# Query blocks in token order: a stationary operand that is read with stride 1, 4 or 16

## The chip, the cores and the metric

The kernel runs on one core of a Trainium2 chip. The metric is the device time of one execution in microseconds (us). Before the change the median of three runs is 3264.48 us (3257.29 to 3268.2).

## The reference

One layer of a hybrid decoder for 2048 tokens of width 1024, in float32. A normalised input is multiplied by one wide matrix, and the columns of the product feed three mixers (a state-space scan, a dilated attention, a short convolution), whose outputs are gated, merged and projected. What matters here is the attention: 8 heads of width 64, and three groups of queries over the same keys and values.

```
ATTN_PATTERNS = ((128, 1), (512, 4), (2048, 16))     # window, dilation
# query t attends to keys t, t-d, t-2d, ..., t-window
length = s // dilation
def residues(t):   # tokens of one residue modulo the dilation stand together
    return t.reshape(bsz, length, dilation, h, dh).transpose(0, 2, 1, 3, 4)
qb = residues(q) in blocks of 128;  kb, vb = this block of residues and the one before it
scores = einsum("brnqhd,brnkhd->brnhqk", qb, kb) * 64 ** -0.5, then a band mask
p = exp(scores - max);  o = p @ v / sum(p);  lse = max + log(sum(p))
```

With dilation r the sequence falls into r residues, and a block is 128 queries of one residue: tokens r apart. The outputs of the three groups are mixed by a softmax over their lse.

## The kernel before

The kernel is a row of stages, each a block in which every engine has its own list of instructions and waits for the others on semaphores. The order of the work is written out by hand.

**The projection stage** (`projection_stage`, line 88) forms the product transposed: a block of 128 columns of the wide matrix gives a PSUM tile of 128 channels x 2048 tokens (`acc`, two slots in turn). Each float32 operand is split into an upper and a lower float32r part, and `span_of` (line 277) issues three matmuls of 512 tokens per chunk (lines 281 to 283). ScalarE and VectorE take a finished slot while TensorE fills the other. The queries are twelve such tiles, four per group, each of two heads. ScalarE copies the upper part to `stage` (line 409), VectorE subtracts it from `acc` and leaves the lower part in `work` (line 526). Both instructions read `acc` through a view that puts the tokens of one residue together, so the tile is written in residue order. ScalarE's queue stores both parts to `d["qs"]`, where for one head 64 rows of the upper part stand above 64 rows of the lower.

**The attention stage** (`attention_stage`, line 961) goes through four pairs of heads (`PAIRS`, a loop), and in each through 48 steps: two heads (`sl`), three groups (`g`), eight pairs of blocks (`b`). A whole query tile (128 partitions, both parts, x 2048 tokens) is loaded to `q_s[:, g]`, and the keys of the head stand, twice below each other and split in an upper and a lower part, in `k_hi` and `k_lo`, in token order. `strided(ap, g)` (line 1013) is the view of one residue of a tile in token order; `blocks[g]` lists the residue and block number of each of the 16 blocks. TensorE does for a step: `score` (line 1140), for each of two blocks a matmul with the 128 queries as the stationary operand and 128 or 256 keys as the moving one, against `k_hi` and then `k_lo` (line 1155); `turn` (line 1159), transposes of the exponentiated scores of two steps earlier; `output` (line 1169), the matmuls with the values of four steps earlier, 65 columns wide (line 1179). A first block of a residue has no block before it and takes 128 keys: 1 block of 16 in group 0, 4 in group 1, all 16 in group 2. VectorE masks the scores and takes their maximum (line 1238), ScalarE exponentiates them (line 1207), and both take transposed tiles out of PSUM. At the head of each pair TensorE transposes the values (line 1137): there the stationary operand is the block of `v_t`, read through the same `strided` view, for the three groups in turn, 16 blocks each. SyncE's queue brings the next queries when the scores of their group are done (line 1066).

Of the kernel before, what the change touches and what calls it, by code (L numbers as in the profile page):

```python
# [17 lines left out]
F32R = mybir.dt.float32r  # L18
ALU = mybir.AluOpType
ACT = mybir.ActivationFunctionType  # L20

P = 128
# [9 lines left out]
SLOTS, PATTERNS = 8, ((128, 1), (512, 4), (2048, 16))  # L32
# [55 lines left out]
def projection_stage(nc, w, d, h, wt, v, ident, eps):  # L88
# [16 lines left out]
    with ExitStack() as stack:  # L105
        s = Scope(nc, stack)
        cleared, cleared_sems = s.cleared_sem, lambda name, n: [s.cleared_sem(f"{name}{i}") for i in range(n)]
        raw, w_hi, w_lo, work = wt["raw"], wt["w_hi"], wt["w_lo"], wt["work"]
        stage = s.sb("p_stage", [P, 2, SEQ])
# [6 lines left out]
        acc = s.ps("p_acc", [P, 2, SEQ])  # L116
# [28 lines left out]
        q_hi_made = cleared("p_q_hi_r")  # L145
# [13 lines left out]
        with nc.Block() as block:  # L159
# [167 lines left out]
            def _(act):  # L327
# [62 lines left out]
                with act.Fori(0, pairs["xbc"]) as i:  # L390
                    for k in range(2):
                        slot, use = 1 - k, base["xbc"] + i + k
# [4 lines left out]
                        act.dma_start(d["xbc"][bass.ds(2 * i + k, 1)].rearrange("o p t -> p (o t)"), stage[:, slot]  # L397
                                      ).then_inc(stored[slot], 16)

                for g, (_, r) in enumerate(PATTERNS):  # L400
                    with act.Fori(0, pairs["q0"]) as i:
                        for k in range(2):
                            slot, use, n = 1 - k, base[f"q{g}"] + i + k, 2 * g + i
                            to = d["qs"][bass.ds(4 * g + 2 * i + k, 1)]
                            act.wait_ge(acc_made[slot], use + 2)
                            if g == 0:
                                act.wait_ge(stored[slot], 16 * (base["q0"] + k) + 16)
                            act.wait_ge(hi_stored[slot], 32 * n + 32)
                            act.activation(stage[:, slot].bitcast(F32R).rearrange("p (r m) -> p r m", r=r),
                                           acc[:, slot].rearrange("p (m r) -> p r m", r=r), ACT.Copy  # L410
                                           ).then_inc(q_hi_made, 1)
                            act.wait_ge(q_hi_made, 2 * n + k + 1)
                            for sl in range(2):
                                act.dma_start(to[0, sl, :HDIM], stage[sl * HDIM:(sl + 1) * HDIM, slot]
                                              ).then_inc(hi_stored[slot], 16)
                            act.wait_ge(acc_taken[slot], use + 2)
                            for sl in range(2):
                                act.dma_start(to[0, sl, HDIM:], work[sl * HDIM:(sl + 1) * HDIM, slot]
                                              ).then_inc(lo_stored[slot], 16)
# [21 lines left out]
                for third in range(3):  # L441
                    n = pairs["gates"] // 3
                    at = base["gates"] + third * n
# [20 lines left out]
            def _(dve):  # L464
# [38 lines left out]
                with dve.Fori(0, pairs["xbc"]) as i:  # L503
                    for k in range(2):
                        slot, use, b = 1 - k, base["xbc"] + i + k, 2 * i + k
                        n = 4 * b
# [4 lines left out]
                        for tap in range(3):  # L511
# [3 lines left out]
                                                           cw[:, bass.ds(b, 1), tap], work[:, k, back:], ALU.mult,  # L515
                                                           ALU.add)
                            ins.then_inc(conv_step if tap < 2 else acc_taken[slot], 1)
                for g, (_, r) in enumerate(PATTERNS):
                    with dve.Fori(0, pairs["q0"]) as i:
                        for k in range(2):  # L520
                            slot, use, n = 1 - k, base[f"q{g}"] + i + k, 2 * g + i
                            if g == 0:
                                dve.wait_ge(conv_taken, 2 * 2 * pairs["xbc"] // 2 + 2)
                            dve.wait_ge(lo_stored[slot], 32 * n + 32)
                            dve.wait_ge(q_hi_made, 2 * n + k + 1)
                            dve.tensor_tensor(work[:, slot].bitcast(F32R).rearrange("p (r m) -> p r m", r=r),
                                              acc[:, slot].rearrange("p (m r) -> p r m", r=r),
                                              stage[:, slot].rearrange("p (r m) -> p r m", r=r), ALU.subtract
                                              ).then_inc(acc_taken[slot], 1)
                with dve.Fori(0, SC // P) as f:  # L530
                    use = base["sc"] + 2 * f
# [429 lines left out]
def attention_stage(nc, w, d, ident, raw, y_lo):  # L961
# [17 lines left out]
    with ExitStack() as stack:  # L979
        s = Scope(nc, stack)  # L980
        q_s = s.sb("a_q", [P, 3, SEQ], F32R)
# [28 lines left out]
        def width(g, b):  # L1010
            return (1 if blocks[g][b][1] == 0 else 2) * P

        def strided(ap, g):
            return ap.rearrange("p (m r) -> p r m", r=dil[g])
# [38 lines left out]
        with nc.Block() as block:  # L1053
# [70 lines left out]
            @block.tensor  # L1124
            def _(pe):
                pe.sem_inc(s_made, NS)
                pe.sem_inc(p_turned, 4)
                pe.sem_inc(o_made, 4)
                pe.wait_ge(ones_made, 1)
                with pe.Fori(0, PAIRS) as i:  # L1130
                    pe.wait_ge(v_loaded, 16 * i + 16)
                    for n in range(NV):
                        g = n // 4
                        pe.wait_ge(t_taken[n % 2], TURNS * i + n // 2 + 1)
                        for b in range(4):
                            r, m = blocks[g][n % 4 * 4 + b]
                            last = pe.transpose(ps_t[:, n % 4, b], strided(v_t[:], g)[:, r, m * P:(m + 1) * P], ident[:])
                        last.then_inc(v_turned, 1)

                    def score(j):  # L1140
                        g, sl, b = steps[j]
                        if b == 0:
                            pe.wait_ge(q_loaded[g], 32 * i + 16 * sl + 16)
                            if g == 0:
                                pe.wait_ge(k_made, 2 * i + sl + 2)
                        pe.wait_ge(masked, NS * i + j + 1)
                        bank = ps_s[:, j % 2].rearrange("p e k -> p (e k)")
                        for e in range(2):

                            at = (b + e) * P  # L1150
                            r, m = blocks[g][b + e]
                            n = width(g, b + e)
                            for k, first in ((k_hi, True), (k_lo, False)):
                                keys = strided(k[:, sl], g)[:, r, (m + 1) * P - n:(m + 1) * P]
                                last = pe.matmul(bank[:, (e + 1) * 2 * P - n:(e + 1) * 2 * P], q_s[:, g, at:at + P], keys,  # L1155
                                                 start=first, stop=not first)
                        last.then_inc(s_made, 1)

                    def turn(j):
                        g, sl, b = steps[j]  # L1160
                        pe.wait_ge(exped, NS * i + j + 5)
                        pe.wait_ge(t_taken[j % 2], TURNS * i + (NV + j) // 2 + 1)
                        for e in range(2):
                            for h in range(2 - width(g, b + e) // P, 2):
                                last = pe.transpose(ps_t[:, (NV + j) % 4, 2 * e + h], probs[:, j % 4, e, h * P:(h + 1) * P],
                                                    ident[:])
                        last.then_inc(p_turned, 1)

                    def output(j):
                        g, sl, b = steps[j]  # L1170
                        if j == 0:
                            pe.wait_ge(t_taken[1], TURNS * i + NV // 2 + 2)
                        pe.wait_ge(t_taken[j % 2], TURNS * i + (NV + j) // 2 + 3)
                        if j % 2 == 0:
                            pe.wait_ge(o_taken, 24 * i + j // 2 + 1)
                        for e in range(2):
                            first = 2 - width(g, b + e) // P
                            for h in range(first, 2):
                                last = pe.matmul(ps_o[:, j // 2 % 2, (b + e) % 4, :OUT_W], probs_t[:, j % 4, 2 * e + h],  # L1179
                                                 v_tok[:, g, b + e - 1 + h, sl * OUT_W:(sl + 1) * OUT_W],  # L1180
                                                 start=h == first, stop=h == 1)
                        last.then_inc(o_made, 1)

                    for j in range(NS + 4):
                        if j < NS:
                            score(j)
                        if 2 <= j < NS + 2:
                            turn(j - 2)
                        if j >= 4:
                            output(j - 4)  # L1190
# [695 lines left out]
```

## Time and profile before

| | |
|---|---|
| median of three runs | 3264.48 us |
| lowest and highest | 3257.29 and 3268.2 us |
| the profiled execution | 3256.7 us |
| its span | 3255.0 us |
| granted TensorE clock, mean | 0.982 |
| projection of the queries | about 620 to 880 us of the span |
| attention | about 2257 to 2626 us of the span |

The span runs from the first to the last instruction of the profile. PE is TensorE's matmuls, PEld its weight loads (which overlap the matmuls), DVE VectorE, ACT ScalarE, POOL GpSimd, SP SyncE. A record of a matmul is longer than the distance between two, as matmuls are pipelined: for the pace of TensorE one reads the distance from start to start. L1155 is line 1155 of the kernel; `a_q` is the tile `q_s`, `a_khi` and `a_klo` the keys, `a_pss` the scores in PSUM, `a_v` the values, `p_acc` the tile `acc`.

### The profile page before, as it was taken

How to read it: one execution, taken by the hardware profiler on the slowest of the kernel's cores; microseconds unless marked ns; L12 is line 12 of the kernel's file. 1: busy time of each engine (PE TensorE's matmuls, PEld its weight loads, DVE VectorE, ACT ScalarE, POOL GpSimd, SP SyncE). 2: the span in 40 equal slices, each digit the busy share in tenths (PEclk: the TensorE clock that was granted, in tenths of full speed). 3: DMA queues.
4: the chain of work that ended last, by engine and by line, in shares of the span. 5: the costliest groups of instructions: out<-in, count | busy, mean ns of one | idle time of the engine just before them, and what ended most of it. 6: DMA issues, size and time to landing. Idle time of an engine off the chain costs nothing. (4 is left out here: it accounts for less than half of the span.)

```text
span 3255.0 us, 42118 instructions
## 1 busy us (share of the span) xinstructions
PE 3087.3 (95%) x15420; PEld 2598.0 (80%) x15420; DVE 1072.2 (33%) x1821; ACT 859.7 (26%) x1459; POOL 750.5 (23%) x406
## 2 busy tenths in 40 slices
PE   6999999999999999999999999998899968989798
PEld 5888888888888888888887888887898856778687
DVE  6003434201000011110002544544565567762333
ACT  5110000000000000000113455554566642332232
POOL 7111111111111111112233353451111034421000
PEclk9999999999999999999999999999999989999999
DMA  5121222334421210112324344444544457775543
GB/s 156 61 74 64 75 73 77 87 113 129 116 71 64 77 35 23 39 39 92 97 91 130 106 129 111 117 132 163 149 121 139 143 179 234 237 243 143 173 137 116
DMA packets 333307, 370.78 MB, mean 114 GB/s; under 512 B 22832, under 2 KB 283952, under 8 KB 319664
## 3 DMA queue, kind: packets, MB, share of 16 engines
q1 hardware_dynamic: 314864, 270.51, 28.7%
q10 hardware_dynamic: 16080, 91.23, 8.1%
q0 software_dynamic: 2304, 8.39, 0.7%
q8 instruction: 20, 0.33, 0.0%
q14 instruction: 39, 0.32, 0.0%
HBM read 234.43 MB, written 135.66 MB: 114 GB/s over the span
## 5 line engine op out<-in xcount | busy, mean ns | idle before, releaser
L281 PE MATMUL p_acc<-h,w_hi 128*128 128x512 f32 x2464 | 968.9, 393 | 3.5 <-DVE h L482 3.4
L283 PE MATMUL p_acc<-h,w_lo 128*128 128x512 f32 x2464 | 964.7, 392 | 0.0
L282 PE MATMUL p_acc<-h,w_hi 128*128 128x512 f32 x2464 | 958.8, 389 | 0.0
L283 PEld LDWEIGHTS p_acc<-h,w_lo 128*128 128x128 f32 x2464 | 462.7, 188 | 104.5
L282 PEld LDWEIGHTS p_acc<-h,w_hi 128*128 128x128 f32 x2464 | 462.9, 188 | 101.3
L281 PEld LDWEIGHTS p_acc<-h,w_hi 128*128 128x128 f32 x2464 | 463.1, 188 | 99.8 <-DVE h L482 4.8
L242 POOL CAST w_hi<-raw 128x1024 fp32r<-128x1024 f32 x88 | 91.6, 1041 | 1349.9 <-PE p_acc L283 1344.5
L1556 PE MATMUL b_acc<-b_yhi,b_whi 128*128 128x512 f32 x512 | 206.0, 402 | 44.5 <-DVE b_ylo_ssd L1647 26.5
L244 POOL TENSOR_TENSOR w_lo<-raw,w_hi 128x1024 fp32r<-128x1024 f32 x88 | 212.1, 2410 | 7.0
L379 ACT ACTIVATE p_stage<-p_acc 128x1024 f32<-128x1024 f32 (+1 forms) x45 | 64.2, 1427 | 554.0 <-PE p_acc L283 554.0
L1558 PE MATMUL b_acc<-b_yhi,b_wlo 128*128 128x512 f32 x512 | 203.1, 397 | 0.0
L1207 ACT ACTIVATE a_probs<-a_scores,a_att 128x256 f32<-128x256 f32 (+1 forms) x384 | 155.6, 454 | 101.2 <-DVE a_att L1238 99.0
L509 DVE TENSOR_SCALAR work<-p_acc,p_cw,p_cb 128x2048 f32<-128x2048 f32 x16 | 38.6, 2410 | 383.9 <-PE p_acc L283 383.9
L1238 DVE CUSTOM_DVE_ANT_0 a_scores<-a_pss,a_band 128x256 f32<-128x256 f32 (+1 forms) x384 | 125.1, 363 | 115.9 <-PE a_pss L1155 113.4
L765 PE MATMUL s_acc<-h,w_hi 128*128 128x512 f32 x384 | 162.5, 423 | 0.0
L1179 PE MATMUL a_pso<-a_vt,a_probst 128*128 128x65 f32 x1200 | 156.1, 269 | 0.0
L1556 PEld LDWEIGHTS b_acc<-b_yhi,b_whi 128*128 128x128 f32 x512 | 98.7, 193 | 70.3 <-issue 36.1
L767 PE MATMUL s_acc<-h,w_lo 128*128 128x512 f32 x384 | 150.4, 392 | 0.0
L1179 PEld LDWEIGHTS a_pso<-a_vt,a_probst 128*128 128x128 f32 x1200 | 149.8, 193 | 0.3
L766 PE MATMUL s_acc<-h,w_hi 128*128 128x512 f32 x384 | 149.7, 390 | 0.0
L535 DVE TENSOR_TENSOR work<-p_acc,work 128x2048 f32<-128x2048 f32 x4 | 9.2, 2293 | 417.4 <-PE p_acc L283 417.4
L1432 POOL TENSOR_TENSOR b_wlo<-b_raw,b_whi 128x2048 fp32r<-128x2048 f32 (+2 forms) x20 | 82.1, 4103 | 231.1 <-ACT b_whi L1466 231.1
(196 smaller groups left out, 4208.2 us busy)
## 6 DMA issues: line engine op xcount, KB each, us to landing
raw<-w_in SPq DMA_DIRECT2D x113, 512.0 KB, 4.2
a_q<-s_qs SPq DMA_DIRECT2D x27, 1024.0 KB, 5.7
b_gate<-s_gates SPq DMA_DIRECT2D x48, 512.0 KB, 7.1
s_xbc<-p_stage ACTq DMA_DIRECT2D x16, 1024.0 KB, 3.9
work<-s_xbc SPq DMA_DIRECT2D x16, 1024.0 KB, 6.9
b_att<-s_att SPq DMA_DIRECT2D x24, 528.0 KB, 5.7
s_qs<-p_stage ACTq DMA_DIRECT2D x24, 512.0 KB, 5.5
s_qs<-work ACTq DMA_DIRECT2D x24, 512.0 KB, 8.2
```

Of the source, the lines that this page charges most:

```text
L244: pool.tensor_tensor(w_lo[:, slot], raw[:, slot], w_hi[:, slot], ALU.subtract).then_inc(w_made[slot], 1)
L281: pe.matmul(to, w_hi[:, slot, c], h_hi, start=c == 0, stop=False)
L282: pe.matmul(to, w_hi[:, slot, c], h_lo, start=False, stop=False)
L283: last = pe.matmul(to, w_lo[:, slot, c], h_hi, start=False, stop=c == KC - 1)
L765: pe.matmul(acc_tiled, w_hi[:, slot, b], hi, start=b == 0, stop=False)
L766: pe.matmul(acc_tiled, w_hi[:, slot, b], lo, start=False, stop=False)
L767: last = pe.matmul(acc_tiled, w_lo[:, slot, b], hi, start=False, stop=b == KC - 1)
L1179: last = pe.matmul(ps_o[:, j // 2 % 2, (b + e) % 4, :OUT_W], probs_t[:, j % 4, 2 * e + h], v_tok[:, g, b + e - 1 + h, sl * OUT_W:(sl + 1) ...
L1207: last = act.activation(probs[:, j % 4, e, 2 * P - n:], scores[:, j % 4, e, 2 * P - n:], ACT.Exp, bias=att[:, g, b + e, 2 * OUT_W + sl:2 * ...
L1238: last = dve.tensor_tensor_reduce(out=scores[:, j % 4, e, 2 * P - n:], in0=ps_s[:, j % 2, e, 2 * P - n:], in1=keys[:, 2 * P - n:], scale=- ...
L1556: pe.matmul(to, w_hi[:, k, c], y_hi[:, c, span], start=c == at, stop=False)
L1558: last = pe.matmul(to, w_lo[:, k, c], y_hi[:, c, span], start=False, stop=c == at + n - 1)
```

## The change

The queries are stored in token order: ScalarE's copy and VectorE's subtraction lose their views. The score matmuls then take the 128 queries of a block out of the tile through the `strided` view, with stride 1, 4 or 16 elements in groups 0, 1 and 2. All else, the stores and the loads among it, is as before.

```diff
@@ projection_stage, ScalarE
-                for g, (_, r) in enumerate(PATTERNS):
+                for g in range(3):
 ...
-                            act.activation(stage[:, slot].bitcast(F32R).rearrange("p (r m) -> p r m", r=r),
-                                           acc[:, slot].rearrange("p (m r) -> p r m", r=r), ACT.Copy
-                                           ).then_inc(q_hi_made, 1)
+                            act.activation(stage[:, slot].bitcast(F32R), acc[:, slot], ACT.Copy).then_inc(q_hi_made, 1)
@@ projection_stage, VectorE
-                            dve.tensor_tensor(work[:, slot].bitcast(F32R).rearrange("p (r m) -> p r m", r=r),
-                                              acc[:, slot].rearrange("p (m r) -> p r m", r=r),
-                                              stage[:, slot].rearrange("p (r m) -> p r m", r=r), ALU.subtract
+                            dve.tensor_tensor(work[:, slot].bitcast(F32R), acc[:, slot], stage[:, slot], ALU.subtract
                                               ).then_inc(acc_taken[slot], 1)
@@ attention_stage, TensorE, score
-                            at = (b + e) * P
                             r, m = blocks[g][b + e]
                             n = width(g, b + e)
+                            queries = strided(q_s[:, g], g)[:, r, m * P:(m + 1) * P]
                             for k, first in ((k_hi, True), (k_lo, False)):
                                 keys = strided(k[:, sl], g)[:, r, (m + 1) * P - n:(m + 1) * P]
-                                last = pe.matmul(bank[:, (e + 1) * 2 * P - n:(e + 1) * 2 * P], q_s[:, g, at:at + P], keys,
+                                last = pe.matmul(bank[:, (e + 1) * 2 * P - n:(e + 1) * 2 * P], queries, keys,
                                                  start=first, stop=not first)
```

## Rows read from the trace of the kernel before

**Rows 1.** The page: busy time, share of the span and instructions of each engine.

```profile
PE 3087.3 (95%) x15420; PEld 2598.0 (80%) x15420; DVE 1072.2 (33%) x1821; ACT 859.7 (26%) x1459; POOL 750.5 (23%) x406
```

**Rows 2.** Busy by stretches: us, PE, PEld, DVE, ACT, POOL, clock, DMA share, GB/s. Groups 1, 2.

```profile
2375.88:2392.15 16.27, 16.27 (x123) 15.41 (x123) 9.05 (x40) 10.47 (x22) 4.55 (x1) 1.00 0.18 64
2392.15:2402.63 10.48, 10.48 (x97) 10.48 (x97) 6.55 (x39) 7.19 (x20) 0.00 (x0) 1.00 0.29 101
```

**Rows 3.** Waits of the attention stage: us in total, times, longest.

```profile
DVE a_scores L1238 <- PE a_pss L1155: 113.4, 128, 8.2
...
PE a_pss L1155 <- DVE a_att L1238: 1.7, 4, 0.4
```

**Rows 4.** Lines 409 and 526: durations min/median/max in ns, first and last start.

```profile
L409 ACT ACTIVATE p_stage<-p_acc x12: 1881/1882/1885, 619.9 to 861.1; 128x2048 fp32r<-128x2048 f32 x12
...
L526 DVE TENSOR_TENSOR work<-p_acc,p_stage x12: 2292/2292/2292, 621.8 to 863.0; 128x2048 fp32r<-128x2048 f32 x12
```

**Rows 5.** ScalarE's timeline: start, duration, instruction, idle before it, its releaser.

```profile
663.77 1.88 ACT L409 ACTIVATE p_stage<-p_acc 128x2048 fp32r<-128x2048 f32 x1 [20.13 <-PE p_acc L283]
...
707.65 1.89 ACT L409 ACTIVATE p_stage<-p_acc 128x2048 fp32r<-128x2048 f32 x1 [20.15 <-PE p_acc L283]
...
795.38 1.89 ACT L409 ACTIVATE p_stage<-p_acc 128x2048 fp32r<-128x2048 f32 x1 [20.15 <-PE p_acc L283]
...
839.25 1.89 ACT L409 ACTIVATE p_stage<-p_acc 128x2048 fp32r<-128x2048 f32 x1 [20.15 <-PE p_acc L283]
```

**Rows 6.** Groups by shape in the attention stage: busy us, mean ns, idle before.

```profile
L1155 PE MATMUL a_pss<-a_khi,a_q 128*128 128x256 f32 x216 | 77.2, 370 | 1.7 <-DVE a_att L1238 1.7
...
L1155 PEld LDWEIGHTS a_pss<-a_khi,a_q 128*128 128x128 f32 x384 | 74.5, 194 | 2.6 <-DVE a_att L1238 2.5
...
L1155 PE MATMUL a_pss<-a_khi,a_q 128*128 128x128 f32 x168 | 49.5, 320 | 0.0
```

**Rows 7.** Line 1137 by stretches, strides 4 and 16: PE, PEld, clock, DMA.

```profile
2261.20:2264.40 3.20, 3.20 (x30) 3.20 (x29) 1.00 0.98 401
```

**Rows 8.** Loads of line 1137 with stride 1, 4 and 16: min/median/max ns.

```profile
L1137 PEld LDWEIGHTS a_pst<-ident,a_v x16: 139/141/198, 2351.3 to 2353.0; 128*128 128x128 f32 x16
...
L1137 PEld LDWEIGHTS a_pst<-ident,a_v x13: 197/213/214, 2261.0 to 2262.5; 128*128 128x128 f32 x13
...
L1137 PEld LDWEIGHTS a_pst<-ident,a_v x16: 195/196/204, 2262.6 to 2264.3; 128*128 128x128 f32 x16
```

**Rows 9.** Timeline of the same loads: first start, us to the last end.

```profile
2351.32 1.79 PEld L1137 LDWEIGHTS a_pst<-ident,a_v 128*128 128x128 f32 x16
...
2261.04 1.66 PEld L1137 LDWEIGHTS a_pst<-ident,a_v 128*128 128x128 f32 x13
...
2262.62 1.90 PEld L1137 LDWEIGHTS a_pst<-ident,a_v 128*128 128x128 f32 x16
```

**Rows 10.** Timeline in group 2, of one step.

```profile
2399.48 0.29 PE L1155 MATMUL a_pss<-a_klo,a_q 128*128 128x128 f32 x1
...
2399.59 0.29 PE L1155 MATMUL a_pss<-a_khi,a_q 128*128 128x128 f32 x1
...
2399.95 0.52 PEld L1179 LDWEIGHTS a_pso<-a_vt,a_probst 128*128 128x128 f32 x4
```

**Rows 11.** Timeline in group 1, of two steps.

```profile
2384.45 0.30 PE L1155 MATMUL a_pss<-a_klo,a_q 128*128 128x128 f32 x1
...
2384.57 0.41 PE L1155 MATMUL a_pss<-a_khi,a_q 128*128 128x256 f32 x1
...
2386.25 0.41 PE L1155 MATMUL a_pss<-a_klo,a_q 128*128 128x256 f32 x1
...
2386.48 0.41 PE L1155 MATMUL a_pss<-a_khi,a_q 128*128 128x256 f32 x1
```

**Rows 12.** Timeline in group 0, of one step.

```profile
2409.28 0.28 PE L1155 MATMUL a_pss<-a_klo,a_q 128*128 128x256 f32 x1
...
2409.40 0.28 PE L1155 MATMUL a_pss<-a_khi,a_q 128*128 128x256 f32 x1
```

More of the change, by code:

```diff
@@ L517, in _ @@
                             ins.then_inc(conv_step if tap < 2 else acc_taken[slot], 1)
-                for g, (_, r) in enumerate(PATTERNS):
+                for g in range(3):
                     with dve.Fori(0, pairs["q0"]) as i:
```

## The prediction

> **What bounds the kernel now.** The page comes first. TensorE is busy 95% of the span and nothing else passes 33% [rows 1], but a share over a whole span says nothing of the stretch that the change touches, so the next view is the busy time by stretches, cut where the attention stage goes from one group of heads to the next. The reader is to see that in the stretches of group 1 (dilation 4) and group 2 (dilation 16) TensorE is busy 100% of the time at a granted clock of 1.00, while VectorE is busy 9.05 of 16.27 us and 6.55 of 10.48 us, and ScalarE 10.47 and 7.19 [rows 2]. The waits say the same from the other side: over the stage VectorE waits 113.4 us for TensorE's scores, and the matmuls of the scores wait 1.7 us in all [rows 3]. So in this stage each nanosecond added to the spacing of TensorE's instructions is added to the end, and a nanosecond on VectorE or ScalarE is not. The stage that follows opens with its weights and takes what attention wrote; nothing in it starts earlier because attention is late, so I carry a change of the stage to the end one for one.
>
> **The projection's part.** Two instructions per 128-row block of queries lose their strided view: ScalarE's copy out of PSUM, and VectorE's subtraction. Each runs 12 times, 4 with r = 1, 4 with r = 4, 4 with r = 16. The copy takes 1881 to 1885 ns over all 12 and the subtraction 2292 ns in each of the 12 [rows 4]. The four with r = 1 are already exactly what all twelve become, so the gain is under 8 x 4 ns, and it lies beside TensorE, for which each copy has waited some 20 us [rows 5]. Could the strided reads of PSUM hold TensorE up, so that it would gain? A pair of products takes 707.65 - 663.77 = 43.88 us from copy to copy where r is 1, and 839.25 - 795.38 = 43.87 us where r is 16 [rows 5]. No. Gain: 0. The stores and loads of the queries move the same rows of 2048 contiguous elements: 0.
>
> **The attention's part.** Of line 1155 there are 384 weight loads for the upper part of the keys and as many for the lower, 768 in all, and each reads queries [rows 6]. The 256 of group 0 keep stride 1. The 256 of group 1 go from stride 1 to stride 4 (16 bytes), the 256 of group 2 to stride 16 (64 bytes). No instruction is added, no wait, no DMA. Of group 1, 192 load ahead of a matmul over 256 keys and 64 ahead of one over 128 (12 and 4 of 16 blocks, two matmuls each, eight head passes; the 216 and 168 of the rows are all three groups, for one of the two parts of the keys); all 256 of group 2 are over 128 keys.
>
> The trace of before has a strided stationary operand: the transposes of the values (line 1137) load blocks of v with the same three strides, 16 loads each, against a contiguous identity. At clock 1.00 (for strides 4 and 16 the row stands in [rows 7]) the loads come at this spacing (first start to last end, less one load, over the gaps) [rows 8, 9]:
> - stride 1: (1.79 - 0.141) / 15 = 110 ns
> - stride 4: (1.66 - 0.213) / 12 = 121 ns
> - stride 16: (1.90 - 0.196) / 15 = 114 ns
>
> So a stride costs a load 11 and 4 ns where loads follow one another. What is the spacing in the scores? From the timeline [rows 10 to 12]: between 128-key matmuls of group 2 it is 2399.59 - 2399.48 = 0.11 us; between 128-key ones of group 1 2384.57 - 2384.45 = 0.12 us; between 256-key ones of group 1 2386.48 - 2386.25 = 0.23 us; between contiguous 256-key ones of group 0 2409.40 - 2409.28 = 0.12 us. Two decimals leave some 5 ns either way; I use 112 and 118 for the first two, and the upper bound below is made without them.
>
> Term by term, with the strided load taken from the transposes:
> - group 2: 114 against 112, 2 ns x 256 = 0.5 us
> - group 1 over 128 keys: 121 against 118, 3 ns x 64 = 0.2 us
> - group 1 over 256 keys: a load of 121 ns lies whole inside a matmul that takes 230: 0. If that cover were gone it would be 192 x 121 = 23 us.
> - the first load of a step stands behind the 65-wide output matmuls, whose four loads take 0.52 us with a last one of 0.19, so 0.11 us apiece: 64 steps x 10 ns and 64 x 4 ns = 0.9 us
>
> Sum 1.6 us. Bounds: from below 0 (each load hidden as now; nothing in the change could make a load shorter, since stride 1 is the shortest of the three); from above, of this model, 256 x 11 + 256 x 4 = 3.8 us, every load paying its full difference. I take 1.5 us: these rows are the same instruction with the same strides on the same engine, the nearest that the trace has. They differ in two ways: the values are plain float32, the queries float32r; and the identity on the moving side is contiguous, the keys are not. The rivals live there.
>
> A second reading gives the same size. The moving keys of group 1 come at stride 4 and take 0.23 us for 256, those of group 0 at stride 1 take 0.12 [rows 11, 12]: a strided stream runs at 230 / 256 = 0.90 ns an element. 128 queries at that rate are 115 ns, just what the spacing already is. The doubling is real, but a 128-column load has the room for it.
>
> On this the Trainium skill, "SBUF — State Buffer", in its remark on SBUF's lines, says that a line is 16 bytes, that full bandwidth needs at least two hits per line, and that each crossing to a new line pays. Strides 4 and 16 in float32 cross a line at every element, so by that rule both are penalised alike, and the query loads with them. The doubled moving stream agrees with it; the loads of v do not double [rows 9]. Read as a doubling of every strided load it is the second rival.
>
> **Against the measured time.** The profiled execution took 3256.7 us, 1.7 around its span of 3255.0; with 1.5 it is 3258.2. The median of the runs before is 3264.5, 7.8 above the profiled one, so the forecast is 3266.
>
> **Rivals.**
> - *Longer loads on the path.* The record of a load grows from 141 to 196 ns at stride 16 and to 213 at stride 4 [rows 8], more than the spacing does. If a query load can't hide that growth behind a strided moving stream, each 128-key matmul waits for it: 256 x 55 + 64 x 72 = 18.7 us, while the 256-key ones still cover 213. Time 3283, slower. For it: the records. Against: the same growth cost the transposes 4 ns of spacing, and the query loads already show 194 ns at stride 1 [rows 6]. It decides from the point where a load's growth exceeds what the matmul ahead covers.
> - *The load's time doubles for float32r.* If a contiguous float32r load needs about 112 ns and a strided one twice that, as the moving stream has it, then 256 x (224 - 112) + 64 x (224 - 118) = 35.5 us: 3300. For it: 0.12 to 0.23 us on the moving side [rows 11, 12], and that no float32r load with a stride is in the trace. Against: the rate per element worked out above.
> - *Both strided streams share a path.* Nowhere in the trace are both operands strided. If they were served in turn, load and matmul would add: 256 x 114 + 64 x 121 + 192 x 121 = 60 us, 3325. For it: the case is untested. Against: a strided key stream beside a contiguous query load (0.11 us in group 2 [rows 10]) is no slower than a contiguous identity beside a strided load (114 ns), so either alone leaves the other untouched.
> - *Faster.* It needs TensorE to wait for the queries' evacuation, or a shorter load; [rows 4, 5] show neither. Only the scatter of runs could show it.
>
> **How the numbers follow.** A measurement of this kernel can tell 0.3% (9.8 us) from no change. Forecast (0 to 4 us) 0.75; longer loads 0.11; doubled loads 0.05; shared path 0.05; faster for a cause that I don't see 0.04. The forecast and its scatter are all within 0.3%; the three slower rivals are all beyond it, 0.21, and 0.04 faster leaves 0.75. The range: the runs before lie 7.2 below and 3.7 above their median, so the forecast alone holds 3258 to 3272, and I allow 3 us more below for a third such draw; taking in the first rival at its price carries the upper end to 3284, and what is left out (the two dearer rivals and the faster case) is 0.14.
>
> **What would show it.** In the profile after: the copy and the subtraction still 1.88 and 2.29 us; group 1's stretch 16.3 us (16.27 now) and group 2's 10.5 to 10.6 (10.48 now, 1.31 for each of its eight steps [rows 2]); the gap between 256-key matmuls of group 1 still 0.23. The first rival makes a step of group 2 about 0.22 us longer, the second and third 0.45 us; the third alone also widens the 0.23 to 0.35. The forecast is wrong if any stretch of group 1 or 2 grows by over 0.5 us, or if the median falls below 3255.

## The result: slower by about 1%

The median is 3291.69 us over five runs (3289.06 to 3298.24), against 3267.11 us over five of the kernel before: ratio 1.0085, with a 95% interval of 1.0065 to 1.0105. The time lies above the range that was given (3255 to 3284). The medians differ by 25 us and the profiled executions (3256.7 and 3291.7 us) by 35, because both kernels have executions with a mean granted TensorE clock near 0.982 and others near 0.978 that are 6 to 10 us longer, and by their times four of the five before but only two of the five after are of the longer sort. The two profiles have mean clocks of 0.982 and 0.983, so their traces can be compared with each other.

The page after, with the busy time of each engine, answers to [rows 1]. TensorE has 44 us more of matmuls and 49 more of weight loads; the other engines stay within 1.4 us:

```profile
PE 3131.4 (95%) x15420; PEld 2646.7 (80%) x15420; DVE 1070.8 (33%) x1821; ACT 859.2 (26%) x1459; POOL 750.6 (23%) x406
```

The same stretches of group 1 and group 2 in the second pair of heads (columns as in [rows 2]):

```profile
2381.59:2399.81 18.22, 18.22 (x123) 17.95 (x123) 9.05 (x40) 10.45 (x22) 4.55 (x1) 1.00 0.16 58
2399.81:2413.65 13.84, 13.84 (x97) 13.84 (x97) 6.80 (x39) 7.20 (x20) 0.00 (x0) 1.00 0.19 76
```

Group 1 went from 16.27 to 18.22 us and group 2 from 10.48 to 13.84, with the same instructions at the same clock. There are eight passes over each group: 8 x 1.95 + 8 x 3.36 = 42.5 us by these stretches. 35.0 of them reach the span. TensorE's own waits shrank: it waits 14.9 us for VectorE before the transposes of the values, where it waited 18.5, and a wait of 5.25 us for ScalarE in the first pass became 3.41. That is 5.4 us given back; the rest is a start 1.4 us earlier and small differences in the stages behind. The first pass is the exception among the eight: with that shorter wait, and with the granted clock at 0.50 for 6.8 us of it where it had been for 10.3, its group 1 takes 24.1 us where it took 24.3. Waits of the attention stage after, against 113.4 in [rows 3]; the 18.5 is the row of before under them:

```profile
DVE a_scores L1234 <- PE a_pss L1151: 153.6, 160, 6.1
...
PE a_pst L1133 <- DVE a_vt L1033: 14.9, 3, 5.1
```

```profile
PE a_pst L1137 <- DVE a_vt L1037: 18.5, 3, 6.3
```

Where the time goes is seen in the timeline of TensorE's matmuls (start, duration). First one step of group 2 after the change; [rows 10] has the same place before:

```profile
2410.60 0.44 PE L1151 MATMUL a_pss<-a_khi,a_q 128*128 128x128 f32 x1
2410.87 0.39 PE L1151 MATMUL a_pss<-a_klo,a_q 128*128 128x128 f32 x1
2411.09 0.39 PE L1151 MATMUL a_pss<-a_khi,a_q 128*128 128x128 f32 x1
2411.30 0.40 PE L1151 MATMUL a_pss<-a_klo,a_q 128*128 128x128 f32 x1
...
2412.13 0.44 PE L1151 MATMUL a_pss<-a_khi,a_q 128*128 128x128 f32 x1
```

The distance is 0.22 us (2411.09 - 2410.87) where it was 0.11. The step shown takes 2412.13 - 2410.60 = 1.53 us, and the eight of the stretch 1.73 on average, where it was 1.31: four loads a step at 0.105 each are that 0.42. Group 1, two steps, the second with its first weight loads:

```profile
2381.59 0.46 PE L1151 MATMUL a_pss<-a_khi,a_q 128*128 128x128 f32 x1
2381.87 0.42 PE L1151 MATMUL a_pss<-a_klo,a_q 128*128 128x128 f32 x1
2382.10 0.53 PE L1151 MATMUL a_pss<-a_khi,a_q 128*128 128x256 f32 x1
2382.45 0.42 PE L1151 MATMUL a_pss<-a_klo,a_q 128*128 128x256 f32 x1
...
2383.93 0.31 PEld L1151 LDWEIGHTS a_pss<-a_khi,a_q 128*128 128x128 f32 x1
2383.96 0.58 PE L1151 MATMUL a_pss<-a_khi,a_q 128*128 128x256 f32 x1
2384.14 0.33 PEld L1151 LDWEIGHTS a_pss<-a_klo,a_q 128*128 128x128 f32 x1
...
2384.35 0.42 PE L1151 MATMUL a_pss<-a_klo,a_q 128*128 128x256 f32 x1
2384.38 0.34 PEld L1151 LDWEIGHTS a_pss<-a_khi,a_q 128*128 128x128 f32 x1
2384.59 0.42 PE L1151 MATMUL a_pss<-a_khi,a_q 128*128 128x256 f32 x1
2384.83 0.42 PE L1151 MATMUL a_pss<-a_klo,a_q 128*128 128x256 f32 x1
```

Between 256-key matmuls it is 0.24 us (2384.59 - 2384.35), hardly more than the 0.23 of [rows 11]. But the first distance of the step is 0.39. The step's first load starts only 0.03 us ahead of its matmul (2383.93 and 2383.96) and the second load 0.21 us behind the first, so the second matmul stands two loads of 0.21 us behind the first load: 2384.35 - 2383.93 = 0.42. In the mixed step the loads run late too: 0.28, 0.23 and, although a 256-key matmul is ahead, 0.35. Against the same steps before, a step of two 256-key blocks grew by 0.13 us (2.25 to 2.38, medians of 31 steps at clock 1.00) and a mixed one by 0.36 (1.90 to 2.26); four of each make the 1.95.

In the projection nothing moved. ScalarE's copy and VectorE's subtraction (ns min/median/max) are as in [rows 4]:

```profile
L409 ACT ACTIVATE p_stage<-p_acc x12: 1882/1882/1885, 621.0 to 862.2; 128x2048 fp32r<-128x2048 f32 x12
...
L524 DVE TENSOR_TENSOR work<-p_acc,p_stage x12: 2291/2292/2292, 622.9 to 864.1; 128x2048 fp32r<-128x2048 f32 x12
```

### The profile page after: what moved, and what is told of

Same layout as the page of the kernel before. It is cut to its first block and busy times, and to the rows that moved or that the text cites. A ratio compares the mean times of both kernels' runs of the same rounds, so it can differ in the third digit from the quotient of the medians.

```text
span 3290.0 us, 42118 instructions
## 1 busy us (share of the span) xinstructions
PE 3131.4 (95%) x15420; PEld 2646.7 (80%) x15420; DVE 1070.8 (33%) x1821; ACT 859.2 (26%) x1459; POOL 750.6 (23%) x406
## 5 line engine op out<-in xcount | busy, mean ns | idle before, releaser
L1552 PE MATMUL b_acc<-b_yhi,b_whi 128*128 128x512 f32 x512 | 206.3, 403 | 43.5 <-DVE b_ylo_ssd L1643 24.1
L1234 DVE CUSTOM_DVE_ANT_0 a_scores<-a_pss,a_band 128x256 f32<-128x256 f32 (+1 forms) x384 | 125.2, 364 | 154.7 <-PE a_pss L1151 153.6
L1151 PE MATMUL a_pss<-a_khi,a_q 128*128 128x256 f32 (+1 forms) x384 | 155.3, 412 | 1.7 <-DVE a_att L1234 1.7
```

The source lines that it names most:

```text
L1552: pe.matmul(to, w_hi[:, k, c], y_hi[:, c, span], start=c == at, stop=False)
```

## The experiments

**Are the loads slow alone, or beside strided keys?** Two kernels read the keys flat, one with the changed queries, one with the queries of before. What they leave out is the right keys in groups 1 and 2. In both:

```diff
-                                keys = strided(k[:, sl], g)[:, r, (m + 1) * P - n:(m + 1) * P]
+                                keys = k[:, sl, (b + e + 1) * P - n:(b + e + 1) * P]
```

> The changed kernel with the keys of the scores read with stride 1 in every group (a flat block of the key tile, so the scores of groups 1 and 2 are of other keys); the queries keep strides 1, 4, 16. Theory L (a strided float32r stationary load by itself takes twice the time of a contiguous one, whatever streams beside it): the spacing in group 2 stays 0.21 to 0.22 us and its stretch 13.8 us; the 128-key spacing of group 1 falls only to about 0.21, its 256-key spacing from 0.24 to 0.21 or 0.22 (a load, not the keys, now sets it), its stretch 17 to 18 us. Rival S (the two strided streams share a path, neither is slow alone, as in the transposes of the values): spacing falls to 0.11 or 0.12 in both groups, stretches to 10.5 us (group 2) and about 13.5 us (group 1).

> The kernel before with the keys of the scores read with stride 1 in every group (scores of groups 1 and 2 are of other keys): both operands contiguous, the base line for the run above. Both theories: group 2 stays at 0.11 us and 10.5 us, since a load of 128 columns sets it; group 1 over 256 keys falls from 0.23 to 0.12 us and its stretch from 16.3 to about 13.5 us. If the moving stride were not what makes 0.23, group 1 would stay at 16.3.

The stretches of groups 1 and 2, first with strided queries, then with contiguous ones:

```profile
2388.74:2406.17 17.43, 17.43 (x124) 17.43 (x123) 9.05 (x40) 10.46 (x22) 4.55 (x1) 1.00 0.17 60
2406.17:2419.93 13.76, 13.76 (x97) 13.76 (x97) 6.82 (x39) 7.19 (x20) 0.00 (x0) 1.00 0.24 77
```

```profile
2372.19:2385.81 13.62, 13.62 (x124) 13.62 (x123) 9.04 (x40) 10.35 (x22) 4.57 (x1) 1.00 0.21 77
2385.81:2396.17 10.36, 10.36 (x97) 10.36 (x97) 6.54 (x39) 7.18 (x20) 0.00 (x0) 1.00 0.29 102
```

Contiguous keys leave group 2 at 13.76 us with strided queries and at 10.36 with contiguous ones (13.84 and 10.48 with strided keys). The load is slow whether the keys are strided or not, and the rival of the shared path falls. The 256-key spacing of group 1 with strided queries and flat keys is that of the load alone:

```profile
2391.34 0.40 PE L1151 MATMUL a_pss<-a_klo,a_q 128*128 128x256 f32 x1
2391.58 0.40 PE L1151 MATMUL a_pss<-a_khi,a_q 128*128 128x256 f32 x1
2391.81 0.40 PE L1151 MATMUL a_pss<-a_klo,a_q 128*128 128x256 f32 x1
```

0.23 to 0.24 us for 128 strided elements; the 0.21 that was expected for stride 4 was too low. The second kernel also shows that the 0.23 us of the kernel before comes from the keys' stride: with contiguous keys group 1 takes 13.62 us in place of 16.27. One execution of each took 3288.9 and 3238.5 us, against 3254.7 of the kernel before beside them.

**Why did the transposes not show it?** In the kernel before, the transposes of the values became ordinary matmuls with the identity, in halves of 64 columns, once in float32, once with `v_t` and the identity as float32r. The cut is that of the float32 kernel; the other has `ident_r` for `ident`, a float32r copy:

```diff
-                            last = pe.transpose(ps_t[:, n % 4, b], strided(v_t[:], g)[:, r, m * P:(m + 1) * P], ident[:])
+                            for half in (slice(0, HDIM), slice(HDIM, P)):
+                                last = pe.matmul(ps_t[:, n % 4, b, half], strided(v_t[:], g)[:, r, m * P:(m + 1) * P],
+                                                 ident[:, half], start=True, stop=True)
```

> The kernel before, with each transpose of a block of values replaced by two ordinary float32 matmuls of that block (stationary, stride 1, 4, 16) with the left and the right 64 columns of the identity; same result. Theory T (plain float32 loads are not slowed by a stride, the type is what matters): loads follow one another every 0.11 us at stride 1 and 0.11 to 0.12 at strides 4 and 16. Rival M (only the transposing mode is spared, an ordinary matmul's load doubles in either type): 0.11 at stride 1 and 0.21 or more at strides 4 and 16.

> As v_matmul_f32, but values and identity are float32r (the output is then rounded a little otherwise): a strided float32r load beside a contiguous moving stream of 64 columns, in a kernel where nothing else is changed. Theories L and T: 0.11 us or less at stride 1, 0.21 to 0.22 at strides 4 and 16. Rival S: 0.12 or less at all three strides, since the moving stream is contiguous.

Such a float32 matmul shows two loads in the trace (768 in all for 384 matmuls), a float32r one shows one (384). The timeline of the loads with stride 1, 4 and 16 (first start, us to the last end), float32:

```profile
2385.61 14.18 PEld L1138 LDWEIGHTS a_pst<-ident,a_v 128*128 128x128 f32 x66 [8.83 <-issue]
...
2399.45 15.45 PEld L1138 LDWEIGHTS a_pst<-ident,a_v 128*128 128x128 f32 x66
...
2414.59 13.31 PEld L1138 LDWEIGHTS a_pst<-ident,a_v 128*128 128x128 f32 x61
```

and float32r:

```profile
2358.31 3.65 PEld L1140 LDWEIGHTS a_pst<-a_identr,a_v 128*128 128x128 f32 x32
...
2366.74 6.84 PEld L1140 LDWEIGHTS a_pst<-a_identr,a_v 128*128 128x128 f32 x29 [4.77 <-DVE a_vt L1038]
...
2373.49 7.56 PEld L1140 LDWEIGHTS a_pst<-a_identr,a_v 128*128 128x128 f32 x34
```

With the prediction's working (less one load, over the gaps; the records are 334, 330 and 311 ns, and 192, 329 and 312) the spacing is 213, 233 and 217 ns in float32, and 112, 233 and 220 ns in float32r. The granted clock needs care here: it was 0.50 in all three float32 stretches and in the two strided float32r ones, so no strided load of values was seen at 1.00 in these two runs. The fair partner is a transposing load at clock 0.50. The kernel before has such loads of stride 4 (the last two of the nine are of stride 16; the record is 226 ns). The second row is the stretch they lie in:

```profile
2361.47 1.93 PEld L1137 LDWEIGHTS a_pst<-ident,a_v 128*128 128x128 f32 x9
...
2361.50:2363.00 1.50, 1.50 (x9) 1.50 (x8) 0.50 0.00 0
```

Their spacing is (1.93 - 0.226) / 8 = 213 ns, the same as that of an ordinary contiguous load at this clock. So 213 is the clock's, and the 217 and 220 of stride 16 say little alone. The 233 of stride 4 stands above it, in both types. And while the 213 of a transposing load at stride 4 falls to 121 at clock 1.00 [rows 7, 9], the 0.23 of a strided ordinary load does not fall: it is what the scores of group 1 show at 1.00, and what they show in the 6.8 us of the changed kernel's first pass at 0.50 (2292.80 - 2292.57):

```profile
2292.57 0.42 PE L1151 MATMUL a_pss<-a_klo,a_q 128*128 128x128 f32 x1
2292.80 0.53 PE L1151 MATMUL a_pss<-a_khi,a_q 128*128 128x256 f32 x1
...
2290.60:2297.40 6.80, 6.80 (x34) 6.80 (x32) 2.23 (x10) 2.70 (x7) 3.27 (x1) 0.50 0.01 2
```

The theory that the type matters falls. The rival, that only the transposing mode is spared, is what the runs show: same values, same view, same place in the program. That the moving side is also narrower (64 columns in place of 128) does not lengthen a load, since the contiguous one keeps its 112 ns. Why the transposing mode is spared, no run shows.

```profile
2366.80:2373.20 6.40, 6.40 (x28) 6.40 (x28) 0.50 0.02 5
```

This is the stretch of stride 4 in the float32r run (us, PE, PEld, clock, DMA share, GB/s); its moving stream is contiguous, so the shared path falls a second time. One execution took 3401.2 us in float32 and 3292.2 in float32r.

**Any stride, or the count of lines?** In the changed kernel the queries of group 1 were read with stride 2 and those of group 2 with stride 3:

```diff
-                            queries = strided(q_s[:, g], g)[:, r, m * P:(m + 1) * P]
+                            at = (b + e) * P
+                            x = 1 + g
+                            at = min(at, SEQ - x * P)
+                            queries = q_s[:, g, at:at + x * P].rearrange("p (m x) -> p x m", x=x)[:, 0]
```

> The changed kernel with the queries of group 1 read with stride 2 and those of group 2 with stride 3 (other queries, so the scores of both groups are not the reference's); keys as before. Theory line (a load is slowed once it takes fewer than two of its elements from one 16-byte line): stride 2 costs nothing, so group 1 is as before the change (0.12 us over 128 keys, stretch 16.3 us); stride 3 takes one or two elements per line and lies between 0.11 and 0.22 us in group 2. Rival unit (any stride but 1 costs the whole doubling): 0.21 to 0.23 us in both groups, stretches 18.2 and 13.8 us.

```profile
2376.22:2392.57 16.35, 16.35 (x123) 15.59 (x123) 9.04 (x40) 10.45 (x22) 4.55 (x1) 1.00 0.18 64
2392.57:2405.02 12.45, 12.45 (x98) 12.45 (x97) 6.80 (x39) 7.19 (x20) 0.00 (x0) 1.00 0.23 85
...
2401.19 0.35 PE L1154 MATMUL a_pss<-a_klo,a_q 128*128 128x128 f32 x1
2401.37 0.35 PE L1154 MATMUL a_pss<-a_khi,a_q 128*128 128x128 f32 x1
2401.54 0.35 PE L1154 MATMUL a_pss<-a_klo,a_q 128*128 128x128 f32 x1
```

Stride 2 leaves group 1 at 16.35 us (16.27 before); stride 3 spaces the matmuls of group 2 by (2401.54 - 2401.19) / 2 = 0.175 us, and its stretch lies between 10.48 and 13.84. The rival "any stride but 1" falls. Counted in pieces of 16 bytes, 128 float32 elements touch 96 at stride 3 and 128 at stride 4 or 16: 175 / 96 = 1.8 ns, 233 / 128 = 1.8 ns, 217 / 128 = 1.7 ns. At stride 2 it is 64 pieces, or 117 ns at 1.8, about where an unstrided load is anyway. The four strides also single out 16 bytes: by pieces of 8 bytes stride 2 would cost as much as stride 4, and by pieces of 32 bytes stride 16 would cost twice as much as stride 4. The Trainium skill, "SBUF — State Buffer", section "Specifications (TRN2)", states lines of 16 bytes with at least two hits in each for full bandwidth; the ordinary loads at these four strides agree with it, the boundary at two included. The transposing loads (121 and 114 ns at strides 4 and 16) do not show it. The one execution took 3264.3 us.

**Do the two groups add up?** The change for one group alone, the other as before; both engines' views and the matmuls' choice by group:

```diff
+                    r = r if g not in (1,) else 1          # (2,) in the other kernel; ScalarE and VectorE
...
+                            queries = (strided(q_s[:, g], g)[:, r, m * P:(m + 1) * P] if g in (1,) else
+                                       q_s[:, g, (b + e) * P:(b + e + 1) * P])
```

> The change made for group 1 alone (queries stored in token order and read with stride 4); groups 0 and 2 as in the kernel before. Theory L (each strided float32r load takes 0.23 us in group 1, whatever streams beside it; group 2 untouched): group 1's stretch 18.2 us as after the change (16.27 before), group 2's 10.5 us; seven or eight such stretches make about 14 to 16 us, ratio 1.004 to 1.005. Rival (the two groups interact, for instance by queries that arrive at other times): a sum of this run and the next that differs from the whole change by over 6 us.

> The change made for group 2 alone (stride 16); groups 0 and 1 as before. Theory L: group 2's stretch 13.84 us as after the change (10.48 before), group 1's 16.27; about 24 to 27 us, ratio 1.007 to 1.008. Together with the run for group 1 it should give the whole change, +25 to +35 us.

Group 1 alone: median 3280.45 us, ratio 1.0053 (1.0033 to 1.0072), about the 1.004 to 1.005 expected. Group 2 alone: 3277.84 us, ratio 1.0037 (1.0020 to 1.0053), less than the 1.007 expected. The stretches are as forecast, 18.23 and 10.47 us in the first, 16.27 and 13.84 in the second:

```profile
2388.95:2407.18 18.23, 18.23 (x124) 17.97 (x123) 9.04 (x40) 10.46 (x22) 4.55 (x1) 1.00 0.16 58
2407.18:2417.65 10.47, 10.47 (x98) 10.47 (x97) 6.54 (x39) 7.19 (x20) 0.00 (x0) 1.00 0.29 101
```

```profile
2387.27:2403.54 16.27, 16.27 (x124) 15.42 (x123) 9.05 (x40) 10.45 (x22) 4.55 (x1) 1.00 0.17 64
2403.54:2417.38 13.84, 13.84 (x98) 13.84 (x97) 6.80 (x39) 7.19 (x20) 0.00 (x0) 1.00 0.21 76
```

So the mechanism is local to its group, and the two ratios (0.53% and 0.37%) add to about the 0.85% of the whole. Set beside executions of the kernel before at the same mean clock, group 1 alone costs 13.4 us (medians 3280.5 and 3267.1, all at 0.977 to 0.979) and group 2 alone 20.1 us (3276.5 and 3256.3, all at 0.981 to 0.983), together 33.5, against the 35.0 of the two profiles. By the stretches it would be 15.6 and 26.9; what takes back the last 7 us of group 2 is not resolved further.

**A version that beats both.** The flat keys pointed to it: queries as before, and for group 1 the keys too in residue order. GpSimd, idle most of this stage, copies both parts of a head's keys into a tile that the matmuls of group 1 read:

```diff
+                        pool.tensor_copy(k4_hi[:].rearrange("p (r m) -> p r m", r=dil[1]),
+                                         strided(k_hi[:, sl].bitcast(F32), 1)).then_inc(k4_made, 1)
...
+                        pool.tensor_copy(k4_lo[:].rearrange("p (r m) -> p r m", r=dil[1]),
+                                         strided(k_lo[:, sl].bitcast(F32), 1)).then_inc(k4_made, 1)
...
+                            if g == 1:
+                                pe.wait_ge(k4_made, 4 * i + 2 * sl + 2)
...
+                            for k, k4, first in ((k_hi, k4_hi, True), (k_lo, k4_lo, False)):
+                                keys = (residues(k4[:], g) if g == 1 else strided(k[:, sl], g)
+                                        )[:, r, (m + 1) * P - n:(m + 1) * P]
```

> The kernel before (queries stored in residue order, contiguous loads) with one thing more: GpSimd copies the two parts of the keys of each head into a tile in residue order, which group 1 reads; its moving keys are then contiguous. Same result as the reference. Theory (the moving stride is what makes 0.23 us of the 256-key matmuls in group 1, and TensorE is the bound of the stage): group 1's stretch falls from 16.27 to 13.6 us as with flat keys, 8 x 2.65 = 21 us less by stretches, 16 to 20 less in time, ratio 0.994 to 0.995 against before. Rival (GpSimd's two copies per head, about 4 to 9 us, come late, or GpSimd's work slows VectorE beside it): the first matmul of group 1 waits for GpSimd, and the time is the same or slower.

3239.75 us (3237.67 to 3243.88), ratio 0.9926 against the kernel before (0.9909 to 0.9943). Group 1's stretch is 13.62 us, as expected. The medians differ by 25.9 us, more than the 16 to 20 expected; the profiled executions (3256.7 and 3239.4 us) differ by 17.3. No matmul of the scores waits for the copies. The stretch, and GpSimd's copies in the attention stage:

```profile
2372.90:2386.52 13.62, 13.62 (x124) 13.62 (x123) 9.04 (x40) 10.35 (x22) 5.48 (x2) 1.00 0.21 77
...
L1128 POOL CAST a_klo<-a_klo 128x2048 fp32r<-128x2048 f32 x8 | 32.3, 4040 | 0.0
L1125 POOL CAST a_khi<-a_khi 128x2048 fp32r<-128x2048 f32 x8 | 32.1, 4018 | 4.5 <-PE a_pss L1166 4.5
```

16 copies of 4.0 us are 64 us of GpSimd and none of TensorE's. Most of their time falls into the stretches of other groups; that of group 2 stays at 10.46 us.

## Why the prediction was wrong

**TensorE is the bound of the stage:** right. The stretches compared grew with TensorE at 100% and a clock of 1.00, and VectorE's waits for it grew from 113.4 to 153.6 us.

**The projection gives nothing:** right. The copy still takes 1882 ns and the subtraction 2292, and from the first subtraction of queries to the last it is 241.2 us in both kernels. No wait for the stores and loads of the queries appeared either.

**The strided load, taken from the transposes:** this is the step that failed. The reason given was that "these rows are the same instruction with the same strides on the same engine", but it was not the same kind of load: the transposing load of 121 and 114 ns does not stand for that of an ordinary matmul, which takes 233 and 217. The prediction named two differences, the type and the moving side, and neither is the cause: float32 loads came at 233 ns as float32r ones did, and with contiguous keys the strided loads still came every 0.22 and 0.23 us. The third difference, transpose against matmul, stood in its own description of the rows and was given no chance of its own.

**The second reading,** 0.90 ns an element from the moving stream, so 115 ns for 128: wrong in the same way. The moving stream fetches a strided element in 0.91 ns, an ordinary load in 1.7 to 1.8. A doubling against one's own contiguous rate was there to be read in the moving rows (0.12 to 0.23), and it was argued away by a rate that was carried from the moving operand to the stationary one.

**The terms.** Group 2: 0.5 us forecast, 8 x 3.36 = 26.9 measured. Group 1 over 128 keys and over 256: 0.2 and 0, measured together 15.6. That a 256-key matmul covers the load behind it holds only where the load starts with it (0.24 after 0.23). It does not hold for the second load of a step, which has to follow a first load that starts only at the step's head, behind the output matmuls: 0.39 where it was 0.28 (2386.25 - 2385.97), and so in mixed steps too. The row of before for it:

```profile
2385.97 0.46 PE L1155 MATMUL a_pss<-a_khi,a_q 128*128 128x256 f32 x1
```

The bound from above, 3.8 us, was no bound, since it was made of the same two rows.

**One for one to the end:** nearly. Of 42.5 us by stretches, 35.0 reach the span: where TensorE waits for VectorE and ScalarE, it now arrives later and waits 5.4 us less.

**The rivals.** The second, a load that doubles, is what happened. It had a chance of 0.05 and a price of 35.5 us; the profiles differ by 35.0. That closeness is partly luck: it priced group 1 at 6.8 us, not 15.6, had no give-back, and blamed float32r. Its sign (a step of group 2 longer by 0.45 us) was seen at 0.42. The first rival (18.7 us) took its price from the records of transposing loads, 196 and 213 ns; the strided loads of the scores have records of 300 to 340 ns. The third would have widened every 256-key distance to 0.35, and flat keys would have undone it; they did not. The rule on lines was weighed and set aside on the strength of the transposes; for the ordinary loads measured here it holds.

## What to carry to other kernels

Price a strided stationary operand from a load of an ordinary matmul, never from a transpose, and count how many of its elements share 16 bytes: with 4-byte elements, stride 2 was free here, stride 3 cost half as much again, and strides 4 and 16 cost double. Where a contiguous view can be made by an engine with idle time (here in the evacuation that happens anyway, or on GpSimd), make it there; TensorE pays for the stride again at each load. When the trace lacks the operation, ask in how many ways its nearest row differs, and let each keep a chance of its own size.

## What the runs showed of the hardware

For 128 columns of 4 bytes, the spacing of ordinary weight loads at clock 1.00 was 112 ns at stride 1, 0.12 us at stride 2, 0.175 at stride 3, 0.23 at stride 4 and 0.22 at stride 16. Loads for a transpose took 110, 121 and 114 ns at strides 1, 4 and 16, and a moving stream 0.23 us for 256 elements at stride 4, 0.12 at stride 1. The time of a load at stride 4 did not follow the clock: 233 ns at clock 0.50 and 0.23 us at 1.00. That of a contiguous load did: in group 2 of the kernel with group 1 alone changed, the loads came every 213 ns in the first pass, at clock 0.50, and every 112 ns in the passes at 1.00.

Some 31 to 35 us into the attention stage the granted clock falls from 1.00 to 0.50 (2.4 to 1.2 GHz), and how long it stays there differs between kernels that differ up to there in strides alone: 10.3 us in the kernel before, 6.8 us in the changed one, and 34.1 us in the one with group 1 alone changed. The same stretch in the last of these and in the kernel before:

```profile
2288.70:2322.60 33.90, 31.81 (x152) 31.81 (x153) 10.69 (x56) 14.31 (x36) 4.54 (x1) 0.50 0.18 66
```

```profile
2288.70:2322.60 33.90, 30.76 (x245) 30.70 (x246) 18.21 (x90) 22.16 (x53) 4.53 (x1) 0.85 0.34 102
```

TensorE starts 152 matmuls in it where the clock is 0.50 throughout, and 245 where it is 0.50 for the first third. In the kernel before the fall came inside TensorE's wait of 5.25 us for ScalarE, in the changed one right behind its wait of 3.41. What decides how long it lasts was not tried.
